# Delta-rule stage rewritten, with the z and gate projections run inside its steps and x parked in DRAM

**Trace summary.** The page is one execution under the profiler, slowest core; times in us unless marked ns, Lnnn a source line. Parts: engine busy times, 40 slices in busy tenths (PEclk is TensorE's granted clock), DMA queues, the critical chain, the costliest instruction groups (busy, mean ns, idle before and its releaser), DMA issues. The chain is left out here.

```text
span 2974.8 us, 40256 instructions
## 1 busy us (share of the span) xinstructions
PE 2670.5 (90%) x17130; PEld 2164.7 (73%) x17130; DVE 1292.1 (43%) x1443; ACT 636.3 (21%) x852; POOL 72.8 (2%) x88
## 2 busy tenths in 40 slices
PE   4999999999789778777888698999969999999995
PEld 3888888888557677776666456888748888888874
DVE  6333333333478744443455542444363333333334
ACT  2111111111255211111333331111131111111111
POOL 2000000000010000000000000000010000000000
PEclk7999999999899888788999889999999999999997
DMA  3111111111110000001100001111011111111101
GB/s 85 50 57 50 49 49 44 48 42 49 29 29 28 1 3 3 3 3 37 29 22 1 15 15 57 46 47 49 28 57 50 47 45 49 42 56 45 48 27 57
DMA packets 167517, 110.97 MB, mean 37 GB/s; under 512 B 15336, under 2 KB 158696, under 8 KB 167400
## 3 DMA queue, kind: packets, MB, share of 16 engines
q1 hardware_dynamic: 160720, 109.15, 12.3%
q10 hardware_dynamic: 6680, 0.03, 0.1%
HBM read 104.97 MB, written 4.19 MB: 37 GB/s over the span
## 5 line engine op out<-in xcount | busy, mean ns | idle before, releaser
L472 DVE SCALAR_TENSOR_TENSOR xT<-ps_down,xT 128x1024 f32<-128x1024 f32 x176 | 215.6, 1225 | 247.5 <-PE ps_down L100 247.5
L455 DVE TENSOR_TENSOR w_lo<-w_raw,w_hi 128x1024 fp32r<-128x1024 f32 x132 | 163.6, 1253 | 352.5 <-ACT w_hi L409 352.5
L409 ACT ACTIVATE w_hi<-w_raw 128x1024 fp32r<-128x1024 f32 x132 | 136.9, 1053 | 745.1 <-PE ps_down L100 395.7
L96 PE MATMUL ps_gate<-n_hi,w_hi 128*128 128x512 f32 x704 | 220.8, 395 | 35.7 <-DVE n_lo_hi L269 25.1
L96 PE MATMUL ps_down<-h_hi,w_hi 128*128 128x512 f32 x704 | 218.2, 391 | 7.6 <-issue 7.6
L98 PE MATMUL ps_gate<-n_lo_hi,w_hi 128*128 128x512 f32 x704 | 218.5, 392 | 0.0
L100 PE MATMUL ps_gate<-n_hi,w_lo 128*128 128x512 f32 x704 | 218.1, 391 | 0.0
L98 PE MATMUL ps_down<-h_lo,w_hi 128*128 128x512 f32 x704 | 217.8, 391 | 0.0
L100 PE MATMUL ps_down<-h_hi,w_lo 128*128 128x512 f32 x704 | 217.6, 390 | 0.0
L98 PE MATMUL ps_up<-n_lo_hi,w_hi 128*128 128x512 f32 x704 | 216.7, 389 | 0.0
L96 PE MATMUL ps_up<-n_hi,w_hi 128*128 128x512 f32 x704 | 216.7, 389 | 0.0
(11 more groups left out here) (303 smaller groups left out, 4104.9 us busy)
## 6 DMA issues: line engine op xcount, KB each, us to landing
w_raw<-in_ffn_w_gate SPq DMA_DIRECT2D x44, 512.0 KB, 3.7
w_raw<-in_ffn_w_up SPq DMA_DIRECT2D x44, 512.0 KB, 3.7
w_raw<-in_ffn_w_down SPq DMA_DIRECT2D x44, 512.0 KB, 3.6
w_raw<-in_w_in SPq DMA_DIRECT2D x44, 512.0 KB, 3.6
x_in<-in_x SPq DMA_DIRECT2D x8, 512.0 KB, 3.9
w_raw<-in_w_out SPq DMA_DIRECT2D x8, 512.0 KB, 3.5
y_out<-y SPq DMA_DIRECT2D x8, 512.0 KB, 2.6
w_raw<-in_w_branch_a SPq DMA_DIRECT2D x8, 256.0 KB, 3.0
```

The lines of the kernel that those rows point to most:

```text
L96: pe.matmul(bank, w_hi, x_hi[:, h * HALF:(h + 1) * HALF], start=start, stop=False)
L409: act.activation(ring.hi[:, slot(k)], ring.raw[:, slot(k)], ACT.Copy).then_inc(ring.hi_made, 1)
L455: dve.tensor_tensor(ring.lo[:, slot(k)], ring.raw[:, slot(k)], ring.hi[:, slot(k)].bitcast(F32), ALU.subtract).then_inc(ring.lo_made, 1)
L472: dve.scalar_tensor_tensor(out=c.xT[:, d, :], in0=ps_d[:, d % 2].rearrange("p h t -> p (h t)"), scalar=0.5, in1=c.xT[:, d, :], op0=ALU.mul ...
```

**Old kernel.**

| what | us |
|---|---|
| median of 3 runs | 2977.3 (2975.35 to 2978.68) |
| the profiled execution, first to last instruction (span) | 2974.8 |
| `dn_phase` (first instruction 1004.8, next stage's 1382.7) | 377.9 |
| `branch_norm_phase` (to 1798.5) | 94.0 |
| `merge_phase` (to 2166.3) | 367.8 |
| PE busy over the span | 2670.5 (90%) |

**Task.**

```python
x = x + 0.5 * swiglu_ffn(rms_norm(x, ffn1_norm), ...)
h = rms_norm(x, mix_norm); proj = h @ w_in
# proj is split into q,k,v of the delta net (3 x 512), z (512), a, b (8 each),
# q, k, v of differential attention (3 x 512) and gate logits (2 x 1024)
u = t_inv @ (v * beta);  w = t_inv @ (kb * exp(gc))      # per chunk of 64, 8 heads
def step(state, xs):                                     # 16 chunks, one after the other
    v_new = u_n - w_n @ state
    o_n = q_n @ state + attn_n @ v_new
    state = state * cd_n + k_n^T @ v_new
o_dn = rms_norm(o_dn, dn_out_norm) * silu(z);  y_a = o_dn @ w_branch_a
y_b = rms_norm(o_df, diff_subln) * (1 - lam_init) @ w_branch_b
x = x + (sigmoid(gate_a) * y_a + sigmoid(gate_b) * y_b) @ w_out
x = x + 0.5 * swiglu_ffn(rms_norm(x, ffn2_norm), ...);  return rms_norm(x, final_norm)
```

**Patch.**

- **x is parked.** In `dn_project_phase` SP stores xT to a DRAM tensor `x_kept`, 8 DMAs of 512 KB, ahead of the loads of the later weights. `dn_phase` lays its tiles over xT's place (`Overlay`), and `merge_phase` loads x back, 8 DMAs, behind the first tiles it needs.
- **`dn_phase` is rewritten.** The columns of gc and beta are made once for all 16 chunks (`columns`). U is kept as the transposed inverse, U and W lie together (`UW`) and are subtracted in one DVE instruction. In place of `kbe`, `wtn` and `vb` PE makes (k exp gc) times the state, DVE subtracts it from v (`v`), PE multiplies by U, DVE by beta: v_new. The output comes out transposed. POOL now makes `kg`, `qd`, the 5 masked matrices `lev` and the faded state. The preparation of the next step stands between the matmuls of this step's state. Loops are unrolled.
- **Projections inside the steps.** 20 weight tiles (4 of z, 16 of the gates), in 40 halves of 24 matmuls, run 5 to a step, two before and three behind `first_w`. ACT copies each half to `side_stage`, SP stores it to the DRAM tensor `side_kept`.
- **`branch_norm_phase` and `merge_phase`** load z and the gate logits from `side_kept`. Their projections are gone. The merge is unrolled; DVE makes the 16 additions to x in one run.

The diff's core, less 8 columns of indentation; lines removed are not repeated here:

```diff
@@ dn_project_phase, SyncE block
     for kind in range(3):
         load(0, kind)
+    for d in range(DC):
+        sp.dma_start(x_kept[d], c.xT[:, d, :]).then_inc(x_stored, 16)
     with sp.Fori(1, HP) as i:
         for kind in range(3):
             load(i, kind)
+    sp.wait_ge(x_stored, 16 * DC)
@@ dn_phase, rewritten
+    NT = HP + 2 * DC
+    SHARE = [NH * NT * m // STEPS for m in range(STEPS + 1)]
+    FIRST = 2
...
+def _(sp):
+    def load(t):
+        past(sp, ring.lo_made, t - 1)
+        sp.dma_start(ring.raw[:, t % 2], side_weight(t)).then_inc(ring.landed[t % 2], 16)
+    load(0)
+    load(1)
+    for t in range(NT):
+        if t + 2 < NT:
+            load(t + 2)
+        for h in range(NH):
+            n = NH * t + h
+            sp.wait_ge(s["staged"], n + 1)
+            sp.dma_start(side[t, :, h * HALF:(h + 1) * HALF], stage[:]).then_inc(s["stored"], 16)
+    sp.wait_ge(s["stored"], 16 * NH * NT)
+@block.gpsimd
+def _(pool):
+    def grown(m):
+        pool.wait_ge(s["gc_exp"], m + 1)
+        past(pool, s["kS_ps"], C2 * m)
+        pool.tensor_tensor(kg[:], pair_of(kT, m), eg[:], ALU.mult).then_inc(s["kg_made"], 1)
+        past(pool, s["o_ps"], m)
+        pool.tensor_tensor(qd[:], pair_of(qT, m), eg[:], ALU.mult).then_inc(s["qd_made"], 1)
+    def levels(m):
+        pool.wait_ge(s["at_made"], m + 1)
+        for lv in range(1, LV + 1):
+            n = LV * m + lv - 1
+            past(pool, s["M_ps"], C2 * (n - 1))
+            pool.tensor_tensor(lev[:, n % 2], at[:], over(c.masks[:, lv]), ALU.mult).then_inc(s["lev_made"], 1)
+    def fade(m):
+        for j in range(C2):
+            k = C2 * m + j
+            pool.wait_ge(s["S_made"], k + 1)
+            if j == 0:
+                past(pool, s["o_ps"], m)
+            else:
+                pool.wait_ge(s["o_first"], m + 1)
+            pool.tensor_tensor(S[:, (k + 1) % 2], S[:, k % 2], bch(eg[:, j, :, CH - 1]),
+                               ALU.mult).then_inc(s["S_faded"], 1)
+    for m in range(STEPS):
+        if m:
+            fade(m - 1)
+        grown(m)
+        levels(m)
+    fade(STEPS - 1)
...
+    def gc_rows(m):
+        past(pe, s["gc_exp"], m)
+        for hp in range(HP):
+            last = pe.matmul(ps_gc[:, :, hp, :], c.sel[0:R, hp], gc[:, m * C2 * CH:(m + 1) * C2 * CH],
+                             start=True, stop=True)
+        last.then_inc(s["gc_ps"], 1)
...
+    def side_half(n):
+        t, h = n // NH, n % NH
+        pe.wait_ge(ring.lo_made, t + 1)
+        past(pe, s["staged"], n - 1)
+        xs = slice(h * HALF, (h + 1) * HALF)
+        for d in range(DC):
+            w_hi, w_lo = ring.hi[:, t % 2, d], ring.lo[:, t % 2, d]
+            pe.matmul(ps_side[h], w_hi, c.n_hi[:, d, xs], start=(d == 0), stop=False)
+            pe.matmul(ps_side[h], w_hi, c.n_lo[:, d, xs], start=False, stop=False)
+            last = pe.matmul(ps_side[h], w_lo, c.n_hi[:, d, xs], start=False, stop=(d == DC - 1))
+        last.then_inc(s["side_ps"], 1)
+    def first_w(m):
...
+    def levels(m):
+        pe.wait_ge(s["W_made"], m + 1)
+        for lv in range(1, LV + 1):
+            n = LV * m + lv - 1
+            for j in range(C2):
+                if j == 0:
+                    pe.wait_ge(s["lev_made"], n + 1)
+                if lv > 1:
+                    pe.wait_ge(s["UW_made"], C2 * (n - 1) + j + 1)
+                for hp in range(HP):
+                    last = pair(ps_m[j][:, 0, hp], lev[:, n % 2, j, hp], UW[:, j, 1, hp])
+                last.then_inc(s["M_ps"], 1)
+            for j in range(C2):
+                pe.wait_ge(s["M_made"], C2 * n + j + 1)
+                for hp in range(HP):
+                    last = pair(ps_uw[j][:, 0, hp], M[:, j, hp], UW[:, j, 0, hp])
+                    if lv < LV:
+                        last = pair(ps_uw[j][:, 1, hp], UW[:, j, 0, hp], M[:, j, hp])
+                last.then_inc(s["UW_ps"], 1)
+    def grown_state(m, j):
+        k = C2 * m + j
+        pe.wait_ge(s["kg_made"], m + 1)
+        pe.wait_ge(s["S_made"], k + 1)
+        for hp in range(HP):
+            last = pair(ps_m[0][:, 0, hp], kg[:, j, hp], S[:, k % 2, hp])
+        last.then_inc(s["kS_ps"], 1)
...
+    def solve(m, j):
+        k = C2 * m + j
+        pe.wait_ge(s["UW_made"], C2 * (LV * m + LV - 1) + j + 1)
+        pe.wait_ge(s["R_made"], k + 1)
+        for hp in range(HP):
+            last = pair(ps_m[1][:, 0, hp], UW[:, j, 0, hp], v[:, j, hp])
+        last.then_inc(s["TR_ps"], 1)
...
+    def grow_state(m, j):
+        k = C2 * m + j
+        pe.wait_ge(s["kd_made"], m + 1)
+        pe.wait_ge(s["vnew_made"], k + 1)
+        for hp in range(HP):
+            last = pair(ps_uw[0][:, 0, hp], kd[:, j, hp], vnew[:, hp])
+        last.then_inc(s["dS_ps"], 1)
+        pe.wait_ge(s["att_made"], m + 1)
+        pe.wait_ge(s["qd_made"], m + 1)
+        pe.wait_ge(s["UW_made"], C2 * LV * (m + 1))
+        for hp in range(HP):
+            out = ps_uw[1][:, j, hp]
+            pair(out, S[:, k % 2, hp], qd[:, j, hp], True, False)
+            last = pair(out, vnew[:, hp], rel[:, j, hp], False, True)
+        last.then_inc(s["o_ps"] if j else s["o_first"], 1)
+    def state_and_next(m):
+        grown_state(m, 0)
+        if m + 1 < STEPS:
+            gc_rows(m + 1)
+        solve(m, 0)
+        if m + 1 < STEPS:
+            k_nat(m + 1)
+        grow_state(m, 0)
+        grown_state(m, 1)
+        if m + 1 < STEPS:
+            v_nat(m + 1)
+        solve(m, 1)
+        if m + 1 < STEPS:
+            kk(m + 1)
+        grow_state(m, 1)
+        if m + 1 < STEPS:
+            kq(m + 1)
...
+    kq(0)
+    for m in range(STEPS):
+        if m:
+            pe.wait_ge(s["o_made"], m)
+        for n in range(SHARE[m], SHARE[m] + FIRST):
+            side_half(n)
+        first_w(m)
+        for n in range(SHARE[m] + FIRST, SHARE[m + 1]):
+            side_half(n)
+        levels(m)
+        state_and_next(m)
...
+    def side_out(n):
+        if n >= NH and n % NH == 0:
+            hi(n // NH + 1)
+        act.wait_ge(s["side_ps"], n + 1)
+        past(act, s["stored"], 16 * n)
+        act.activation(stage[:], ps_side[n % NH], ACT.Copy).then_inc(s["staged"], 1)
+    def decays(m):
+        act.wait_ge(s["rel_low"], m + 1)
+        act.activation(rel[:], rel[:], ACT.Exp).then_inc(s["rel_exp"], 1)
+        act.activation(ecol[:], ecol[:], ACT.Exp).then_inc(s["ecol_exp"], 1)
+        if m:
+            act.wait_ge(s["S_faded"], C2 * m)
+        act.activation(eg[:], ps_gc[:], ACT.Exp).then_inc(s["gc_exp"], 1)
...
+    def prelude(m):
+        g, b = (bc(cols[:, kind, C2 * m:C2 * (m + 1)]) for kind in (G_COL, B_COL))
+        dve.wait_ge(s["gc_ps"], m + 1)
+        past(dve, s["o_ps"], m)
+        dve.tensor_tensor(ecol[:], ps_gc[:, :, :, CH - 1], cols[:, G_COL, C2 * m:C2 * (m + 1)], ALU.subtract)
+        own(dve.tensor_tensor(rel[:], ps_gc[:], g, ALU.subtract))
+        dve.tensor_scalar(rel[:], rel[:], 0.0, None, ALU.min).then_inc(s["rel_low"], 1)
+        dve.wait_ge(s["rel_exp"], m + 1)
+        own(dve.tensor_tensor(rel[:], rel[:], over(c.masks[:, 6]), ALU.mult))
+        past(dve, s["lev_made"], LV * m)
+        own(dve.tensor_tensor(at[:], rel[:], b, ALU.mult))
+        dve.wait_ge(s["g_ps"], m + 1)
+        ins = dve.tensor_tensor(at[:], at[:], ps_g[:], ALU.mult)
+        ins.then_inc(s["at_made"], 1)
+        dve.wait_ge(s["at_made"], m + 1)
+        past(dve, s["TR_ps"], C2 * m)
+        u = UW[:, :, 0]
+        own(dve.tensor_tensor(u, at[:], over(c.masks[:, 0]), ALU.mult))
+        dve.tensor_tensor(u, over(c.ident2[:]), u, ALU.subtract).then_inc(s["U_made"], 1)
+        dve.wait_ge(s["q_ps"], m + 1)
+        dve.tensor_tensor(rel[:], rel[:], ps_q[:], ALU.mult).then_inc(s["att_made"], 1)
+        dve.wait_ge(s["k_ps"], m + 1)
+        dve.wait_ge(s["ecol_exp"], m + 1)
+        past(dve, s["dS_ps"], C2 * m)
+        dve.tensor_tensor(kd[:], ps_k[:], bc(ecol[:]), ALU.mult).then_inc(s["kd_made"], 1)
...
+            for j in range(C2):
+                dve.wait_ge(s["UW_ps"], C2 * n + j + 1)
+                parts = UW[:, j] if lv < LV else UW[:, j, 0:1]
+                dve.tensor_tensor(parts, parts, ps_uw[j][:, 0:parts.shape[1]],
+                                  ALU.subtract).then_inc(s["UW_made"], 1)
...
+    def state(m):
+        for j in range(C2):
+            k = C2 * m + j
+            dve.wait_ge(s["kS_ps"], k + 1)
+            dve.wait_ge(s["v_made"], m + 1)
+            dve.tensor_tensor(v[:, j], v[:, j], ps_m[0][:, 0], ALU.subtract).then_inc(s["R_made"], 1)
+            dve.wait_ge(s["TR_ps"], k + 1)
+            if j:
+                dve.wait_ge(s["o_first"], m + 1)
+            else:
+                past(dve, s["o_ps"], m)
+            dve.tensor_tensor(vnew[:], ps_m[1][:, 0], bch(cols[:, B_COL, k]), ALU.mult).then_inc(
+                s["vnew_made"], 1)
+            after = S[:, (k + 1) % 2]
+            dve.wait_ge(s["S_faded"], k + 1)
+            dve.wait_ge(s["dS_ps"], k + 1)
```

(109 more changed lines are left out.)

516 lines of the change are left out of this document (161 added, 355 removed).

**Estimate beforehand.** PE was taken to bound the merge, and a chain over PE, ACT and DVE `dn_phase`. Delta stage +82, branch norm -30 and merge -138 sum to -86: span 2889, median 2891 us, range 2860 to 2935.

**Effect.**

| | before | changed |
|---|---|---|
| median of four runs each (us) | 2977.75 | 2878.38 |
| their lowest and highest | 2975.35, 2978.68 | 2876.53, 2882.21 |
| span of the profiled execution | 2974.8 | 2876.2 |

The account below looks back on a forecast made before the run.

Parts of the forecast that it names:

- Halves, 27.1 a step: `dn_phase`: five halves of 24 matmuls add 27.1 us a step on PE, hiding only what comes before and behind `first_w`.
- Levels 3.49, one step 54.9: `dn_phase`: each of five levels takes 3.49 us as before; a whole step sums to 54.9 us, eight to 439.
- Prologue 18, and 3 for a cold first half: `dn_phase`, ahead of the first step: 18 us of preparation at 1.2 GHz, plus 3 for the first half at low clock.
- +82: `dn_phase` as a whole: 460 us against 377.9; bounds +46 (51 a step) and +124 (60 a step).
- POOL 1.7 a product, U at 10 to 11.5 us: `dn_phase`: POOL products take 1.7 us and delay DVE, so U comes at 10 to 11.5 us, needed at about 12.9.
- Rival 1: `dn_phase`: the lock between POOL and DVE shows, 5.2 us a step, +42, kernel at 2933; chance 0.13.
- Subtractions with an operand in PSUM are not blocked: `dn_phase` levels: DVE's subtractions keep their length beside POOL's masks; otherwise the sum would be 136 us higher.
- Branch norm -30: `branch_norm_phase`: PE's 43 us of projections go and DVE's chain is next: -30 us, bounds -22 and -33.
- Merge -138: `merge_phase`: 230 us against 367.8, with six rounds 159 in all; bounds -167 and -94.
- Rival 2: `merge_phase`: the merge goes cold, a round of 33 in place of 26.5, +39, kernel at 2930; chance 0.10.
- Rival 3: `dn_phase`: clock stays at 1.2 GHz, +48 a step, slower than before, 3275 if throughout, 3006 at 30%; chance 0.05.
- No other stage changes by over 3 us: Stages elsewhere: a change of over 3 us in any of them would show the prediction wrong.

Follow-up runs that it names:

- bare_clean: Changed kernel without the delta stage's projections (halves) and without the side weights' loads and splits: 2741.8 us, ratio 0.9206 to the kernel before.
- first_0: Changed kernel with no half ahead of `first_w` and all five behind it: 2958.8 us, ratio 0.9929 to the kernel before.
- pool_late: Changed kernel, two halves still ahead of `first_w`, with POOL's two products with exp(gc) held back until U is made: 2880.2 us, ratio 0.9673.
- first_0_pool_late: Changed kernel with no half ahead of `first_w` and POOL's two products with exp(gc) held back until U is made: 2937.1 us, ratio 0.9857.
- gates_two: Changed kernel with two buffers for each gate in the merge, DVE's order as it was: 2879.0 us, ratio 0.9672 to the kernel before.
- first_1: Changed kernel with one half ahead of `first_w` and four behind it: 2900.1 us, ratio 0.9739 to the kernel before.
- gates_two_order: Changed kernel with two buffers per gate and DVE's merge order changed, additions ahead of the second gated product and sum: 2856.3 us, ratio 0.9595.
- pause: Changed kernel with 40 further DVE products at the end of the delta stage, resting PE before attention: 2898.5 us, ratio 0.9734.

**Why the prediction was right, point by point.**

- **Halves, 27.1 a step, as a block in PE's queue:** right. They take 27.2, and they hide what comes before `first_w` (`bare_clean`, `first_0`).
- **Levels 3.49, one step 54.9:** a step took 54.2. A level is 3.34, with one subtraction in place of two overlapping ones and a wait of PE of 0.16 where 0.25 was the earlier trace rows; the five took 15.7 us against 16.5. State and preparation took 9.7 against 9.4, and of the 1 us of waits little came.
- **Prologue 18, and 3 for a cold first half:** 16.6 and 0: the granted clock was 0.50 up to 1018 us and 1.00 when the first half began at 1020.5. With the steps (434 us and not 439) this is the 9 us by which +82 was too high. The bound of +46 for steps of 51 us was a slip: its own terms give +51.
- **POOL 1.7 a product, U at 10 to 11.5 us:** this step was mis-sized. A product is 1.3 to 1.75 us, and U came 8.4 us after the copy of the outputs began, which is 7.6 after the halves' start (1190.7 against 1183.1), because only three DVE products met POOL and they lost 2.3 us together. The margin was 3.5 us, not "a little". It did not enter the sum, since the halves cover either value. Rival 1's lock exists and does not show: `pool_late` gains nothing, `first_0_pool_late` 21.7 us.
- **Subtractions with an operand in PSUM are not blocked:** right, 687 ns. The traces agree with both: the subtractions keep their length beside POOL's masks, and three products of two SBUF inputs took 1.75, 0.95 and 1.67 us beside POOL and 0.69 in `first_0_pool_late`.
- **The loop's end:** gone, and worth 31 us in the old stage.
- **Branch norm -30:** -30.9, with two misses that cancel. The first value was to come some 9 us behind the reciprocal's start, and came 10.4 behind it, since the spreads ran at 1.2 GHz; from it to the end of the last split were 31.6 us and not 33.
- **Merge -138:** -145.9. PE was idle for 4.8 us ahead of `branches(1)` and not some 10, as `branches(0)`, begun behind 14.4 us without work, took 13.7 us and not 10.9; the start hangs on the weight's DMA all the same. `branches(1)` started at 26.3 (27), `out(0)` ended at 53 (54), additions started 4.9 us after the branches (5). The term that was mis-sized is the round: 25.3 and not 26.5. I had added 0.6 for the gates, which came in time (`gates_two` changes nothing), and 0.9 of low clock, which came in some rounds only (1.6 in each of those). I had put PE's idle time in a round near 4 us; it is 2.7.
- **Rival 2** is there in part: low clock, but behind two stalls and not in whole rounds. **Rival 3** did not come: the clock of the delta stage was 1.00 from the first half on. That it could is shown by `first_1`, where some 1.86 us without work ahead of `first_w` were followed by 1.2 GHz for a while in five steps of seven.
- **No other stage changes by over 3 us:** wrong by the attention's +5.5. The same 1232 matmuls kept PE busy 7.0 us longer at a granted clock of 0.88 on average, 0.92 before. In the profiled runs of this study the stage took 321.6 to 327.8 us, and it was 321.6 to 321.8 in the three with an old or a bare delta stage and its loads, but 324.4 in `bare_clean`, 323.4 in `gates_two_order` and 325.7 after the rest in `pause`. What sets it stays open. In the sum it was luck: these 5.5 us, which nobody forecast, took back a part of what the other terms were too high by.

From the forecast span of 2889 to the 2876 measured: the delta stage was forecast 9.0 too high, the branch norm 0.9 and the merge 7.9, the attention 5.5 too low, and the rest is under 1.
